# Four buffers ahead of the experts' output, and the next stage's first weight units in quarters

## The chip, the cores and the metric

One core of a Trainium2 chip runs the whole model of this case in one launch. TensorE (PE) multiplies matrices and loads their stationary side (PEld); VectorE (DVE), ScalarE (ACT) and GpSimd (POOL) work on whole tiles beside it; SyncE (SP) issues most DMAs. The metric is the device time of one launch in microseconds, the median over several runs. A second number, the span, is the time from the first to the last instruction in the one execution that was profiled.

## The reference, cut to what matters

Two models in a row over 256 tokens of width 1024. The part around the change is the experts of the first model (`peer`): every token picks, with 8 heads, 16 of 16384 experts each, weighs them by a softmax, and sums rows of `v`:

```python
    u_sel = jnp.take(u_tab, idx, axis=0)
    h = jnp.einsum('bthkd,btd->bthk', u_sel, xb)
    a = (jax.nn.gelu(h.astype(jnp.float32)) * g).astype(xb.dtype)
    return jnp.einsum('bthk,bthkd->btd', a, jnp.take(v_tab, idx, axis=0))
```

What follows is the first layer of the second model: `z = gelu(h @ w_in + b_in)`, whose value half is the stage called SV in the kernel. All of it is in fp32.

## The kernel before, in words

A product in fp32 is made of three products of fp32r parts: ACT copies an operand into a **high part** (rounded), DVE or POOL subtracts it from the original and leaves the **low part** in place of the original, and PE adds high x high, low x high and high x low. So each loaded tile passes through ACT, then DVE or POOL, then PE, and each hand-over is a semaphore that counts.

The experts are not gathered for most tokens: the kernel multiplies all of them. 192 of the 256 tokens (DENSE) go through all 128 key tiles (N_KEYS) of 128 experts each, with the gate of unpicked experts zero. The last 64 tokens (SPARSE) take only their picked rows of `v`, by an indirect DMA.

**Hidden stage.** For every tile t of `u` (1024 columns, a ring of 8 raw buffers, `rows_raw`) ACT makes the high part (`rows_hi`, two buffers, L1848), POOL or, for every fourth tile from 48 on, DVE makes the low part (L3168, L2647), and PE fills one of three banks (`hidden`, L916 to L939). ACT applies the Gelu two tiles later. From tile 42 on a tile is "wide" (both parts of x in one pass). The gates of four tokens at a time come out of a **gate group**: one-hot tables on DVE, weights on ACT, four matmuls on PE (L962) ahead of certain tiles (GATE_TILE, 48 groups from tile 44 to 122), and on DVE `gates_into_table` (L2671 to L2676). A hidden tile that comes after its tokens' gates is multiplied into the table by POOL, `hidden_into_table` (L3176), called in POOL's program order three tiles behind the low part of tile t; it waits for the hidden tile and for the gates that it needs (`GATES_FIRST`). ACT computes an Exp for the gates at tile EXP_TILE, which needs another function table than the Gelu. SP stores the sparse tokens' hidden values in DRAM after each round of 8 tiles, and ACT waits for an earlier store before it writes over their buffers.

**Output stage.** For every tile t of `v` (the same ring of 8 raw buffers, loaded by SP as PE gives tile t-8 free): ACT makes the high part (L1927), and for each pair of tiles the high parts of the activations, `a_hi`, and a copy for the low ones (L1915, L1916); DVE makes v's low part (L2719) and the activations' low part, `a_lo` (L2713); PE makes ten matmuls of 512 columns (`output`, L989 to L998) into four open banks, high parts first, and those that need v's low part last. There are two buffers of v's high part and two of pairs, so ACT waits for `rows_used` of tile t-2. In between, DVE adds 64 gathered rows, weighted, for the sparse tokens (`selected_sum`, L2709, at the tiles SUM_TILE from 15 to 120, about three in five tiles): two banks in PSUM hold that sum. POOL fetches these rows by indirect DMA in a ring of three (`fetch_rows`, L3197), each after the sum three before, and the sparse hidden values, 64 small ones in bursts of 8 (`fetch_hidden`, L3190). The order of every engine is written out by hand; nothing is planned at run time.

While the stage runs, SP loads the next stage's five first weight units into table space that is used up. ACT makes the high parts of the first two units (SV and SV + 1) whole, ahead of the rounds of tiles 112 and 120 (`units_ahead`, L1728), and POOL their low parts in quarters at tiles 120 to 127 (`unit_lo_piece`, L3153), each behind a wait for that tile's v high part.

Of the kernel before, what the change touches and what calls it, by code (L numbers as in the profile page):

```python
# [6 lines left out]
P = 128  # L7
D = 1024
KT = D // P
SEQ = 256  # L10
# [149 lines left out]
def build(nc, d_x, d_const, d_param, d_rows, d_ring, d_k12, d_u, d_v, d_up, d_down, d_brow, d_final, d_out, upto=99):  # L160
# [151 lines left out]
    key1_parts = lambda b: hot[b][:, 1:3, :, :]  # L312
    a_hi = [view(f"a_hi{i}", w, [2, DENSE], F32R) for i, w in enumerate((ROWS_AT, XT_AT))]
    a_hi_f = [t[:, :, :].bitcast(F32) for t in a_hi]
    a_lo = [view(f"a_lo{i}", w, [2, SEQ], F32R) for i, w in enumerate((EXTRA_AT + D, XT_AT + 2 * DENSE))]
    assert ROWS_AT + 2 * DENSE <= MASKS_AT and 2 * DENSE + 2 * SEQ <= D
# [235 lines left out]
    with nc.Block() as block:  # L552
# [3 lines left out]
        def _(pe):  # L556
# [422 lines left out]
            def output(i, q, places=whole_tile, first=False, last=False):  # L979

                t = i * ROWS_RING + q

                hi, lo = (w[q // 2 % 2][:, q % 2, :] for w in (a_hi, a_lo))
                first_hi, first_lo, both = hi[:, 0:P], lo[:, 0:P], lo[:, P:2 * P]
                pe.wait_ge(S("v_hi_ready"), t + 1)
                pe.wait_ge(S("a_hi_ready"), t + (2 - q % 2))
                for c, h in places:
                    if c == 0:
                        mm(out_bank(0, h), first_hi, half_rows(rows_hi[q % 2], h), start=first, stop=False, skip_group_check=True)  # L989
                pe.wait_ge(S("a_lo_ready"), i * (ROWS_RING // 2) + (q // 2 + 1))  # L990
                for c, h in places:
                    if c == 0:
                        mm(out_bank(0, h), first_lo, half_rows(rows_hi[q % 2], h), start=False, stop=False, skip_group_check=True)
                    else:
                        mm(out_bank(1, h), both, half_rows(rows_hi[q % 2], h), start=first, stop=False, skip_group_check=True)
# [676 lines left out]
        def _(act):  # L1672
# [240 lines left out]
            def activations_hi(t, p):  # L1913

                A(a_hi[p % 2][:, :, :], table[:, bass.ds(t, 2), 0:DENSE], ACT.Copy).then_inc(S("a_hi_ready"), 1)  # L1915
                A(a_lo[p % 2][:, :, DENSE:], table[:, bass.ds(t, 2), P:DENSE], ACT.Copy).then_inc(S("a_hi_ready"), 1)  # L1916

            def output_round(i, first=False, last=False):

                for q in range(ROWS_RING):  # L1920
                    t = i * ROWS_RING + q
                    act.wait_ge(S(f"u{q}_loaded"), i * 16 + 16 * (N_KEYS // ROWS_RING + 1))
                    if first and q < 2:
                        act.wait_ge(S("hidden_filled"), N_KEYS + q - 1)
                    else:
                        act.wait_ge(S("rows_used"), t - 1)
                    A(rows_hi[q % 2][:, :], rows_raw[q][:, :], ACT.Copy).then_inc(S("v_hi_ready"), 1)  # L1927
                    if first and q == 0:
# [12 lines left out]
                    if q % 2 and not (last and q == ROWS_RING - 1):  # L1941
                        activations_hi(t + 1, (q + 1) // 2)

            output_round(0, True)
            with act.Fori(1, N_KEYS // ROWS_RING - 2) as i:
                output_round(i)
            for n in range(2):
                if upto >= 5:
                    units_ahead(UNIT_AT["SV"] + n)
                output_round(N_KEYS // ROWS_RING - 2 + n, last=n == 1)  # L1950
            if upto < 5:
# [290 lines left out]
        def _(ve):  # L2242
# [468 lines left out]
            def activations_lo(p):  # L2711
                ve.wait_ge(S("a_hi_ready"), 2 * p + 1)
                V.tensor_tensor(a_lo[p % 2][:, :, 0:DENSE], table[:, 2 * p:2 * p + 2, 0:DENSE], a_hi_f[p % 2], ALU.subtract).then_inc(S("a_lo_ready"), 1)  # L2713

            activations_lo(0)
            for t in range(N_KEYS):
                q = t % ROWS_RING
                ve.wait_ge(S("v_hi_ready"), t + 1)
                V.tensor_tensor(rows_lo[q][:, :], rows_raw[q][:, :], rows_hi_f[q % 2], ALU.subtract).then_inc(S("v_lo_ready"), 1)  # L2719
                if t % 2 and t + 1 < N_KEYS:  # L2720
# [412 lines left out]
        def _(g):  # L3133
# [66 lines left out]
            rows_tile = [SUM_TILE[0] - 6] * GATHER_RING + SUM_TILE[0:PICKED - GATHER_RING]  # L3200
            for e in range(N_KEYS - 3, N_KEYS):
                hidden_into_table(e)
            for t in range(N_KEYS):
# [245 lines left out]
```

## Time and profile before

| | |
|---|---|
| median of 3 runs | 1665.07 us (1663.89 to 1665.68) |
| the profiled execution | 1667.08 us, its span 1665.1 us |
| granted TensorE clock | 0.999 of full speed over the span |
| busy: PE / PEld | 1626.6 us (98%) / 1419.4 us (85%) |
| busy: DVE / ACT / POOL | 1102.4 (66%) / 1045.5 (63%) / 1082.8 us (65%) |
| DMA | 330.36 MB, mean 198 GB/s |
| hidden stage, first to last tile on PE | about 290 to 687 us |
| output stage, first to last tile on PE | 687.5 to 991.6 us |

PE is busy almost throughout, but the mean over the program hides two kinds of stretch: some where PE alone sets the pace, and some where DVE, POOL and the DMA engines are nearly as full as PE and each late hand-over leaves a gap. Times in the views are microseconds from the start of the span; "idle before <- X" says what ended an engine's idle time.

### The profile page before, as it was taken

Reading aid. Unit: us, or ns where it says so; the run is one execution under the profiler, and the core shown is the slowest. Engines: PE = TensorE matmul, PEld = TensorE weight load, DVE = VectorE, ACT = ScalarE, POOL = GpSimd, SP = SyncE. Lnnn points to the kernel's source line nnn. Section 1 sums busy time; section 2 is a strip of 40 time slices with the busy share of each in tenths; the row PEclk is TensorE's granted clock in tenths of the full one; section 3 lists DMA queues with packets and bytes.
Section 4 is the critical chain, followed back from the end, with each engine's and each line's share of the span. In section 5 each row is a group of like instructions: output and inputs, shape, how many; then the busy total and the mean of one; then the engine's idle time right before and its main releaser. Section 6 shows DMA issues by size and latency. Waiting matters only on the chain.

```text
span 1665.1 us, 30339 instructions
## 1 busy us (share of the span) xinstructions
PE 1626.6 (98%) x11334; PEld 1419.4 (85%) x11334; DVE 1102.4 (66%) x1971; ACT 1045.5 (63%) x1910; POOL 1082.8 (65%) x506
## 2 busy tenths in 40 slices
PE   8999999999999999999999999999999999999998
PEld 6888889999888888878787769888888889888887
DVE  5324232997687787579999986455557976755555
ACT  5558653545888888655565657666558845265655
POOL 6974776788767777786776337656567462736463
PEclk9999999999999999999999999999999999999999
DMA  8543444466555555799999945455553411255551
GB/s 311 194 160 127 152 177 177 140 197 185 182 183 180 176 178 174 219 317 359 354 378 404 411 184 177 183 206 193 186 172 122 171 27 57 76 203 191 188 191 73
DMA packets 96116, 330.36 MB, mean 198 GB/s; under 512 B 32928, under 2 KB 33456, under 8 KB 78592
## 3 DMA queue, kind: packets, MB, share of 16 engines
q1 hardware_dynamic: 84544, 295.06, 51.6%
q0 software_dynamic: 11312, 33.68, 5.4%
q8 instruction: 74, 1.21, 0.3%
q14 instruction: 42, 0.34, 0.1%
q10 hardware_dynamic: 144, 0.07, 0.0%
HBM read 322.47 MB, written 5.24 MB: 197 GB/s over the span
## 4 chain that ended last, share of the span: by engine, by line
PE 76%; POOL 7%; DVE 6%; DMA 5%; issue 3%; ACT 3%; DVEq 0%; SPq 0%; ACTq 0%; POOLq 0%
PE bank L1118 8%; PE bank L933 8%; PE bank L1139 7%; PE bank L939 7%; PE bank L1122 4%; PE bank L1262 4%; POOL stat L3190 4%; PE bank L675 4%; PE bank L681 4%; PE bank L676 4%; DMA gathered<-in_v,picked_row 2%; PE bank L935 2%; PE bank L936 2%; PE bank L704 2%; POOL gathered L3197 2%
## 5 line engine op out<-in xcount | busy, mean ns | idle before, releaser
L3153 POOL TENSOR_TENSOR unit_lo<-unit_raw,unit_hi 128x2048 fp32r<-128x2048 f32 (+1 forms) x86 | 336.2, 3930 | 153.0 <-ACT unit_hi L1728 126.2
L3168 POOL TENSOR_TENSOR rows_lo<-rows_raw,rows_hi 128x1024 fp32r<-128x1024 f32 x108 | 261.5, 2423 | 48.6 <-ACT rows_hi L1848 48.5
L3234 POOL TENSOR_TENSOR up_lo<-up_raw,up_hi 128x2048 fp32r<-128x2048 f32 x22 | 111.3, 5060 | 160.7 <-ACT up_hi L2009 126.5
L1927 ACT ACTIVATE rows_hi<-rows_raw 128x1024 fp32r<-128x1024 f32 x128 | 135.9, 1062 | 123.5 <-PE bank L998 115.2
L1728 ACT ACTIVATE unit_hi<-unit_raw 128x2048 fp32r<-128x2048 f32 x70 | 134.0, 1919 | 66.8 <-PE bank L681 36.8
L2719 DVE TENSOR_TENSOR rows_lo<-rows_raw,rows_hi 128x1024 fp32r<-128x1024 f32 x128 | 160.1, 1256 | 23.5 <-ACT rows_hi L1927 23.2
L933 PE MATMUL bank<-x_lo_hi,rows_hi 128*128 128x512 f32 x688 | 172.3, 392 | 0.0
L1848 ACT ACTIVATE rows_hi<-rows_raw 128x1024 fp32r<-128x1024 f32 x128 | 135.2, 1057 | 53.1 <-PE bank L939 53.0
L1118 PE MATMUL bank<-x_lo_hi,up_hi 128*128 128x512 f32 x640 | 159.8, 392 | 0.1
L939 PEld LDWEIGHTS bank<-x_lo_hi,rows_lo 128*128 128x128 f32 x1024 | 136.0, 191 | 12.5 <-POOL rows_lo L3168 6.8
L939 PE MATMUL bank<-x_lo_hi,rows_lo 128*128 128x256 f32 x1024 | 144.4, 284 | 2.0 <-POOL rows_lo L3168 1.8
L933 PEld LDWEIGHTS bank<-x_lo_hi,rows_hi 128*128 128x128 f32 x688 | 123.7, 189 | 22.1
L3197 POOL DMA_INDIRECT gathered<-in_v,picked_row x64 | 92.3, 1443 | 68.1 <-DVE bank L2709 57.2
L1118 PEld LDWEIGHTS bank<-x_lo_hi,up_hi 128*128 128x128 f32 x640 | 116.2, 189 | 21.8 <-issue 0.3
L2024 ACT ACTIVATE acc<-bank,param 128x256 f32<-128x256 f32 x88 | 49.7, 565 | 101.8 <-DVE bank L2830 101.8
L3238 POOL TENSOR_TENSOR down_lo<-down_raw,down_hi 128x2048 fp32r<-128x2048 f32 x22 | 101.6, 4617 | 8.9 <-ACT down_hi L2013 8.9
L3190 POOL DMA_INDIRECT stat<-kept_hidden,picked_place x64 | 85.4, 1334 | 23.7 <-issue 19.2
L1122 PEld LDWEIGHTS bank<-x_lo_hi,up_lo 128*128 128x128 f32 x640 | 87.3, 190 | 6.2
L1122 PE MATMUL bank<-x_lo_hi,up_lo 128*128 128x256 f32 x640 | 89.2, 282 | 0.0
L998 PE MATMUL bank<-rows_lo,a_hi 128*128 128x512 f32 x256 | 81.1, 397 | 7.3 <-DVE rows_lo L2719 7.1
L2832 DVE SCALAR_TENSOR_TENSOR acc<-bank,param,acc 128x255 f32<-128x255 f32 x88 | 42.5, 483 | 68.8 <-ACT acc L2024 68.8
L2709 DVE SCALAR_TENSOR_TENSOR bank<-gathered,stat,bank 128x1024 f32<-128x1024 f32 x63 | 81.0, 1285 | 7.8 <-DMA gathered<-in_v,picked_row 7.5
(516 smaller groups left out, 4231.4 us busy)
## 6 DMA issues: line engine op xcount, KB each, us to landing
unit_raw<-in_ring SPq DMA_DIRECT2D x69, 1024.0 KB, 4.9
rows_raw<-in_u SPq DMA_DIRECT2D x128, 512.0 KB, 3.8
rows_raw<-in_v SPq DMA_DIRECT2D x128, 512.0 KB, 6.5
up_raw<-in_up SPq DMA_DIRECT2D x44, 1024.0 KB, 5.2
down_raw<-in_down SPq DMA_DIRECT2D x22, 1024.0 KB, 4.9
unit_raw<-in_ring SPq DMA_DIRECT2D x20, 256.0 KB, 3.5
kept_hidden<-sparse_act SPq DMA_DIRECT2D x16, 256.0 KB, 4.7
const<-in_const SPq DMA_DIRECT2D x1, 1792.0 KB, 14.5
```

Of the source, the lines that this page charges most:

```text
L933: mm(o[:, :], hi[:, k, :], x_both(k), start=k == 0, stop=False, skip_group_check=True)
L939: m = mm(o[:, SEQ:], lo[:, k, :], xu_hi[:, k, :], start=False, stop=k == KT - 1, skip_group_check=wide)
L1118: mm(o[:, :], tile(up_hi, k), x_both(k), start=k == 0, stop=False, skip_group_check=True)
L1122: t = mm(o[:, SEQ:], tile(lo, k), xf_hi[:, k, :], start=False, stop=k == KT - 1, skip_group_check=True)
L1728: A(hi_tile(h)[:, :], unit_raw[SLOT_OF[n]][:, :], ACT.Copy).then_inc(S("unit_hi_ready"), 1)
L1848: A(rows_hi[q % 2][:, :], rows_raw[q][:, :], ACT.Copy).then_inc(S("u_hi_ready"), 1)
L1927: A(rows_hi[q % 2][:, :], rows_raw[q][:, :], ACT.Copy).then_inc(S("v_hi_ready"), 1)
L2719: V.tensor_tensor(rows_lo[q][:, :], rows_raw[q][:, :], rows_hi_f[q % 2], ALU.subtract).then_inc(S("v_lo_ready"), 1)
L3153: return nc.gpsimd.tensor_tensor(unit_lo[SLOT_OF[n]][:, w], unit_raw[SLOT_OF[n]][:, w], hi, ALU.subtract)
L3168: nc.gpsimd.tensor_tensor(rows_lo[q][:, :], rows_raw[q][:, :], rows_hi_f[q % 2], ALU.subtract).then_inc(S("u_lo_by_gpsimd"), 1)
L3190: nc.gpsimd.indirect_dma_start(picked_h[:, n:n + 1], None, kept.rearrange("e p (t o) -> (e p t) o", o=1), bass.IndirectOffsetOnAxis(ap=pic ...
L3197: nc.gpsimd.indirect_dma_start(gathered[n % GATHER_RING][:, :], None, d_v.rearrange("a b d -> (a b) d"), bass.IndirectOffsetOnAxis(ap=pick ...
```

## The change

- In the output stage v's high parts get four buffers (two more where the one-hot tables of the hidden stage were) and the activations' pairs four (two more where the hidden activations were). ACT waits for `rows_used` of tile t-4 instead of t-2.
- The high parts of units SV and SV + 1 are made in quarters, one quarter behind each of the tiles 88, 90, 92, 94 and 98, 100, 102, 104 in ACT's order; the low parts in quarters behind tiles 96, 99, ... 117 in POOL's order, no longer at 120 to 127.
- In the hidden stage POOL multiplies a hidden tile into the table five tiles behind instead of three, and ACT's Exp comes at tile 36 instead of 34.

```diff
-EXP_TILE, PICK_TILE, GATES_FROM, WIDE_FROM = 34, 40, 42, 42
+UNIT_HI_TILE = [88, 90, 92, 94, 98, 100, 102, 104]
+UNIT_LO_TILE = [96, 99, 102, 105, 108, 111, 114, 117]
+EXP_TILE, PICK_TILE, GATES_FROM, WIDE_FROM = 36, 40, 42, 42
+TABLE_AFTER = 5
...
+    rows_hi += [view(f"rows_hi{2 + i}", HOT_AT + D * i, [D], F32R) for i in range(2)]
+    V_HI = len(rows_hi)
+    PAIR_W = 2 * DENSE + 2 * SEQ
+    a_hi = [view(f"a_hi{i}", w, [2, DENSE], F32R) for i, w in enumerate((ROWS_AT, XT_AT, FREE_AT, FREE_AT + PAIR_W))]
...
+            def unit_hi_piece(n, i):
+                n += UNIT_AT["SV"]
+                if i == 0:
+                    wait_loaded(act, n)
+                w = slice(i * UNIT_W // 4, (i + 1) * UNIT_W // 4)
+                t = A(hi_tile(SPLIT_UNITS.index(n))[:, w], unit_raw[SLOT_OF[n]][:, w], ACT.Copy)
+                if i == 3:
+                    t.then_inc(S("unit_hi_ready"), 1)
+                    made[0] += 1
...
-                    else:
-                        act.wait_ge(S("rows_used"), t - 1)
-                    A(rows_hi[q % 2][:, :], rows_raw[q][:, :], ACT.Copy).then_inc(S("v_hi_ready"), 1)
+                    elif not first or q >= V_HI:
+                        act.wait_ge(S("rows_used"), t - (V_HI - 1))
+                    A(rows_hi[q % V_HI][:, :], rows_raw[q][:, :], ACT.Copy).then_inc(S("v_hi_ready"), 1)
+                    if isinstance(t, int) and t in UNIT_HI_TILE and upto >= 5:
+                        unit_hi_piece(*divmod(UNIT_HI_TILE.index(t), 4))
...
-                if t - 3 >= MIXED_FROM:
-                    hidden_into_table(t - 3)
+                if t - TABLE_AFTER >= MIXED_FROM:
+                    hidden_into_table(t - TABLE_AFTER)
...
-                q = t - (N_KEYS - ROWS_RING)
-                if q >= 0:
+                if t in UNIT_LO_TILE:
+                    q = UNIT_LO_TILE.index(t)
                     n = UNIT_AT["SV"] + q // 4
                     g.wait_ge(S("v_hi_ready"), t + 1)
```

## Rows read from the trace of the kernel before

**Rows 1.** Output stage: stretch, its length; PE, PEld, DVE, ACT, POOL; clock, DMA, GB/s.

```profile
827.00:905.00 78.00, 78.00 (x345) 64.18 (x344) 73.28 (x75) 46.70 (x69) 55.79 (x44) 1.00 1.01 388
905.00:966.00 61.00, 59.61 (x259) 47.71 (x258) 55.30 (x57) 37.04 (x54) 22.61 (x15) 1.00 1.03 409
```

**Rows 2.** Timeline of PE, starts of hidden tiles 42, 102 to 105, 127: start, us.

```profile
420.14 0.63 PE L933 MATMUL bank<-x_lo_hi,rows_hi 128*128 128x512 f32 x2
...
607.29 2.00 PE L933 MATMUL bank<-x_lo_hi,rows_hi 128*128 128x512 f32 x8
...
610.09 2.00 PE L933 MATMUL bank<-x_lo_hi,rows_hi 128*128 128x512 f32 x8
...
613.36 2.00 PE L933 MATMUL bank<-x_lo_hi,rows_hi 128*128 128x512 f32 x8
...
617.52 0.86 PE L933 MATMUL bank<-x_lo_hi,rows_hi 128*128 128x512 f32 x3
...
684.74 0.63 PE L933 MATMUL bank<-x_lo_hi,rows_hi 128*128 128x512 f32 x2
```

**Rows 3.** Timeline of PE, starts of output tiles 0, 59, 77, 119 and 127.

```profile
687.53 0.63 PE L989 MATMUL bank<-rows_hi,a_hi 128*128 128x512 f32 x2
...
827.34 0.61 PE L989 MATMUL bank<-rows_hi,a_hi 128*128 128x512 f32 x2
...
868.13 0.62 PE L989 MATMUL bank<-rows_hi,a_hi 128*128 128x512 f32 x2
...
966.38 0.62 PE L989 MATMUL bank<-rows_hi,a_hi 128*128 128x512 f32 x2
...
988.33 0.40 PE L989 MATMUL bank<-rows_hi,a_hi 128*128 128x512 f32 x1
```

**Rows 4.** Waits, hidden stage (298 to 687 us): us in total, times, longest.

```profile
POOL table L3176 <- DVE table L2676: 56.2, 29, 4.9
...
PEld bank L939 <- POOL rows_lo L3168: 6.8, 15, 1.1
```

**Rows 5.** Timeline of POOL at hidden tiles 103 and 104; idle before in brackets.

```profile
613.08 0.50 POOL L3176 TENSOR_TENSOR table<-hidden_act,table 128x144 f32<-128x144 f32 x1 [4.19 <-DVE table L2676]
613.54 2.40 POOL L3168 TENSOR_TENSOR rows_lo<-rows_raw,rows_hi 128x1024 fp32r<-128x1024 f32 x1
```

**Rows 6.** Timeline of ACT ahead of the Gelu of tile 32.

```profile
395.95 1.28 ACT L1878 ACT_TABLE_LOAD   x1 [1.97 <-DMA kept_hidden<-sparse_act]
```

**Rows 7.** Timeline of PE, starts of hidden tiles 34 and 36.

```profile
395.38 0.28 PE L935 MATMUL bank<-x_lo_hi,rows_hi 128*128 128x256 f32 x1
...
402.22 0.28 PE L935 MATMUL bank<-x_lo_hi,rows_hi 128*128 128x256 f32 x1
```

**Rows 8.** Waits of DVE, output stage (687.5 to 992 us).

```profile
DVE rows_lo L2719 <- ACT rows_hi L1927: 23.2, 39, 1.6
DVE bank L2709 <- DMA gathered<-in_v,picked_row: 7.5, 8, 2.7
```

**Rows 9.** Timelines of POOL and DVE: the gather and the sum of tile 20.

```profile
728.43 1.29 POOL L3197 DMA_INDIRECT gathered<-in_v,picked_row  x1 [0.30 <-issue]
...
735.96 1.29 DVE L2709 SCALAR_TENSOR_TENSOR bank<-gathered,stat,bank 128x1024 f32<-128x1024 f32 x1 [2.71 <-DMA gathered<-in_v,picked_row]
```

**Rows 10.** Loads of v (tile rows_raw), and timeline of ACT at 930 us.

```profile
DMA to landing us min/median/max: 3.5/6.7/15.0
...
930.15 1.06 ACT L1927 ACTIVATE rows_hi<-rows_raw 128x1024 fp32r<-128x1024 f32 x1 [2.02 <-DMA rows_raw<-in_v]
```

**Rows 11.** Timeline of ACT ahead of tile 112.

```profile
947.21 1.90 ACT L1728 ACTIVATE unit_hi<-unit_raw 128x2048 fp32r<-128x2048 f32 x1
```

**Rows 12.** Timeline of POOL from 955 us; tile a_lo: min/median/max ns.

```profile
955.37 1.67 POOL L3197 DMA_INDIRECT gathered<-in_v,picked_row  x1 [4.41 <-DVE bank L2709]
...
968.88 7.46 POOL L3153 TENSOR_TENSOR unit_lo<-unit_raw,unit_hi 128x512 fp32r<-128x512 f32 x4 [7.83 <-ACT rows_hi L1927]
...
L2713 DVE TENSOR_TENSOR a_lo<-table,a_hi x64: 544/552/1651, 686.5 to 983.4; 128x384 fp32r<-128x384 f32 x64
```

More of the change, by code:

```diff
@@ L312, in build @@
     key1_parts = lambda b: hot[b][:, 1:3, :, :]
-    a_hi = [view(f"a_hi{i}", w, [2, DENSE], F32R) for i, w in enumerate((ROWS_AT, XT_AT))]
+    HOT_AT = FREE_AT + 2 * ROWS_RING * DENSE
+    rows_hi += [view(f"rows_hi{2 + i}", HOT_AT + D * i, [D], F32R) for i in range(2)]
+    rows_hi_f += [t[:, :].bitcast(F32) for t in rows_hi[2:]]
+    V_HI = len(rows_hi)
+    PAIR_W = 2 * DENSE + 2 * SEQ
+    a_hi = [view(f"a_hi{i}", w, [2, DENSE], F32R) for i, w in enumerate((ROWS_AT, XT_AT, FREE_AT, FREE_AT + PAIR_W))]
+    assert 2 * PAIR_W <= HOT_AT - FREE_AT
     a_hi_f = [t[:, :, :].bitcast(F32) for t in a_hi]
-    a_lo = [view(f"a_lo{i}", w, [2, SEQ], F32R) for i, w in enumerate((EXTRA_AT + D, XT_AT + 2 * DENSE))]
+    a_lo = [view(f"a_lo{i}", w, [2, SEQ], F32R) for i, w in enumerate((EXTRA_AT + D, XT_AT + 2 * DENSE, FREE_AT + 2 * DENSE, FREE_AT + PAIR_W + 2 * DENSE))]
     assert ROWS_AT + 2 * DENSE <= MASKS_AT and 2 * DENSE + 2 * SEQ <= D
@@ L981, in output @@
                 t = i * ROWS_RING + q
-                hi, lo = (w[q // 2 % 2][:, q % 2, :] for w in (a_hi, a_lo))
+                hi, lo = (w[q // 2][:, q % 2, :] for w in (a_hi, a_lo))
                 first_hi, first_lo, both = hi[:, 0:P], lo[:, 0:P], lo[:, P:2 * P]
@@ L988, in output @@
                     if c == 0:
-                        mm(out_bank(0, h), first_hi, half_rows(rows_hi[q % 2], h), start=first, stop=False, skip_group_check=True)
+                        mm(out_bank(0, h), first_hi, half_rows(rows_hi[q % V_HI], h), start=first, stop=False, skip_group_check=True)
                 pe.wait_ge(S("a_lo_ready"), i * (ROWS_RING // 2) + (q // 2 + 1))
@@ L992, in output @@
                     if c == 0:
-                        mm(out_bank(0, h), first_lo, half_rows(rows_hi[q % 2], h), start=False, stop=False, skip_group_check=True)
+                        mm(out_bank(0, h), first_lo, half_rows(rows_hi[q % V_HI], h), start=False, stop=False, skip_group_check=True)
                     else:
-                        mm(out_bank(1, h), both, half_rows(rows_hi[q % 2], h), start=first, stop=False, skip_group_check=True)
+                        mm(out_bank(1, h), both, half_rows(rows_hi[q % V_HI], h), start=first, stop=False, skip_group_check=True)
                 pe.wait_ge(S("v_lo_ready"), t + 1)
@@ L1913, in activations_hi @@
             def activations_hi(t, p):
-                A(a_hi[p % 2][:, :, :], table[:, bass.ds(t, 2), 0:DENSE], ACT.Copy).then_inc(S("a_hi_ready"), 1)
-                A(a_lo[p % 2][:, :, DENSE:], table[:, bass.ds(t, 2), P:DENSE], ACT.Copy).then_inc(S("a_hi_ready"), 1)
+                A(a_hi[p][:, :, :], table[:, bass.ds(t, 2), 0:DENSE], ACT.Copy).then_inc(S("a_hi_ready"), 1)
+                A(a_lo[p][:, :, DENSE:], table[:, bass.ds(t, 2), P:DENSE], ACT.Copy).then_inc(S("a_hi_ready"), 1)
+            def unit_hi_piece(n, i):
[7 more added lines that the diff above has]
+                    made[0] += 1
             def output_round(i, first=False, last=False):
@@ L1941, in output_round @@
                     if q % 2 and not (last and q == ROWS_RING - 1):
-                        activations_hi(t + 1, (q + 1) // 2)
+                        activations_hi(t + 1, (q + 1) // 2 % (ROWS_RING // 2))
             output_round(0, True)
-            with act.Fori(1, N_KEYS // ROWS_RING - 2) as i:
+            by_loop = UNIT_HI_TILE[0] // ROWS_RING
+            with act.Fori(1, by_loop) as i:
                 output_round(i)
[L1947 to L1950, printed above, removed]
+            for i in range(by_loop, N_KEYS // ROWS_RING):
+                output_round(i, last=i == N_KEYS // ROWS_RING - 1)
             if upto < 5:
@@ L2712, in activations_lo @@
                 ve.wait_ge(S("a_hi_ready"), 2 * p + 1)
-                V.tensor_tensor(a_lo[p % 2][:, :, 0:DENSE], table[:, 2 * p:2 * p + 2, 0:DENSE], a_hi_f[p % 2], ALU.subtract).then_inc(S("a_lo_ready"), 1)
+                V.tensor_tensor(a_lo[p % len(a_lo)][:, :, 0:DENSE], table[:, 2 * p:2 * p + 2, 0:DENSE], a_hi_f[p % len(a_hi)], ALU.subtract).then_inc(S("a_lo_ready"), 1)
             activations_lo(0)
@@ L2718, in _ @@
                 ve.wait_ge(S("v_hi_ready"), t + 1)
-                V.tensor_tensor(rows_lo[q][:, :], rows_raw[q][:, :], rows_hi_f[q % 2], ALU.subtract).then_inc(S("v_lo_ready"), 1)
+                V.tensor_tensor(rows_lo[q][:, :], rows_raw[q][:, :], rows_hi_f[q % V_HI], ALU.subtract).then_inc(S("v_lo_ready"), 1)
                 if t % 2 and t + 1 < N_KEYS:
@@ L3200, in _ @@
             rows_tile = [SUM_TILE[0] - 6] * GATHER_RING + SUM_TILE[0:PICKED - GATHER_RING]
-            for e in range(N_KEYS - 3, N_KEYS):
+            for e in range(N_KEYS - TABLE_AFTER, N_KEYS):
                 hidden_into_table(e)
```

## The prediction

> **What bounds the kernel now.** Read first the busy time in stretches. In both experts' stages PE is busy nearly all the time, so a gain can only come from the gaps in PE's row of tiles. In the output stage DVE is close behind: 73.28 of 78.00 us (94%) between 827 and 905 us, and 55.30 of 61.00 (91%) between 905 and 966 [rows 1]. Read then the starts of the tiles on PE, because a tile has a fixed length and what exceeds it is a stall.
>
> Hidden stage (each of 128 key tiles against all tokens): a wide tile takes 610.09 - 607.29 = 2.80 us, and 613.36 - 610.09 = 3.27 where a gate group stands ahead of it [rows 2]. From tile 42 (420.14) to tile 127 (684.74) there are 85 such steps, 48 of them with a gate group: 37 x 2.80 + 48 x 3.27 = 260.6 us. It took 264.6, so 4.0 us are stalls. One of them stands in the rows: 613.36 to 617.52 is 4.16, 0.89 too long [rows 2].
>
> Output stage (v's tiles times the activations): the step is (868.13 - 827.34) / 18 = 2.266 us. Tile 0 to tile 59 took 139.81 us against 59 x 2.266 = 133.69: 6.1 us lost. Tile 77 to 119: 98.25 against 95.17: 3.1 lost. Tile 119 to 127: 21.95 against 18.13: 3.8 lost. In between nothing. Together 13.0 us [rows 3].
>
> **The change part by part.** The sum is made against the profiled execution's 1667.08 us (span 1665.1 and 2.0 around it), which lies 2.01 above the median of the runs.
>
> 1. *Five tiles instead of three between a hidden tile and its multiplication into the table.* No instruction is added: 86 multiplications on POOL move two tiles later in its order. POOL waited 56.2 us in 29 waits for DVE's table, and PE's weight loads waited 6.8 us in 15 places for the low parts that POOL makes [rows 4]. The two are one thing. At tile 103 POOL came to a multiplication that needs gates which DVE had only at 613.0; it waited 4.19 us, and the low part of tile 104, queued behind it, began at 613.54 instead of when its high part was ready [rows 5]. PE lost 0.89 us there. With two more tiles the gates asked for are those that DVE applied about two tiles (6 us) earlier, more than the longest wait of 4.9 [rows 4]. What is late next is ACT's high part, about 2 us ahead of this low part by the place of its instruction in ACT's order. Bounds: all 4.0 come back, or, if ACT is the next limit, none; below nothing by about 1 us, if the short multiplications now meet the low parts that DVE makes of every fourth tile. I take 3.9.
>
> 2. *The Exp from tile 34 to 36.* At tile 34 ACT loads the Exp table, then waits 1.97 us for the store of the kept activations and only then loads the Gelu table, 1.28 us [rows 6]. Tiles 34 to 36 took 402.22 - 395.38 = 6.84 us on PE instead of 2 x 2.88 (the step of the narrow tiles), so 1.1 are lost [rows 7]. Two tiles later the wait for the store comes without the loads behind it and the loads come without the wait. The two loads still cost ACT 2 x 1.28 us; laid in line from the end of its wait at 395.95, ACT's high parts end at 400.7 and 403.6 for tiles 36 and 37 and their low parts within 0.1 us of PE's need. I take 0.9 (0 to 1.1).
>
> 3. *Four buffers of v's high parts and of activation pairs.* ACT may begin tile t's high part when tile t-4 is done, no longer t-2: 4.5 us earlier. DVE waited 23.2 us in 39 waits for ACT; the other thing that it waits for is a gathered row, 7.5 us in 8 waits [rows 8]. Does the head start reach PE? DVE works in order: the weighted sum of tile 20 stands ahead of the low part of tile 21. It waited 2.71 us for a row whose gather POOL had issued at 728.43, with only 0.30 us of issue ahead of it: POOL was not waiting for DVE but working through its list [rows 9]. A DVE that arrives earlier waits longer, and PE loses the same 2.4 us at tiles 21 and 22. The later losses up to tile 58 follow bursts of the same list. So of the 6.1 us before tile 59 I take 0.3 (0 to 6.1).
> Between 77 and 119 the cause is mixed. DMA moves 409 GB/s at a share of 1.03 between 905 and 966, against 388 just before [rows 1]. A load of v lands after 6.7 us in the median and 15.0 at worst, and at 930.15 ACT had waited 2.02 us for one [rows 10]. A load is issued when its tile's buffer is free and is needed 7 tiles (15.9 us) later less ACT's 1.06, buffers of high parts or not, so the four buffers do nothing against a late load. They help where a late gather or a whole weight unit on ACT was the stall. I take 1.0 of the 3.1 (0 to 3.1).
>
> 4. *The weight units in quarters.* ACT made the high part of a unit in one piece of 1.90 us just ahead of tiles 112 and 120 [rows 11]; now eight quarters stand behind tiles 88 to 104, each at least 0.48 (a quarter) and at most 1.90. ACT is busy 37.04 of 61 us there [rows 1], and a head start, so I cost them at nothing; without the head start each would delay a high part by up to 0.6.
> POOL's eight low pieces move from tiles 120 to 127 to 96, 99 ... 117. In their old place they met DVE: four of them took 7.46 us, and one activations' low part took 1651 ns where the median is 552 [rows 12]. That is most of the 3.8 us lost from tile 119 on; I take 3.5 back (1.5 to 3.8), since DVE then has only low parts and two additions to X.
> In the new place each piece waits in POOL's queue for v's high part (early now) and for the unit's, made two tiles before; queued behind it is the next gather's issue, and DVE's sum waits for that. Price: from 0, where a piece runs beside a sum out of a PSUM bank, to 1.10 us of DVE (1651 - 552) each, 8.8 in all. DVE has some 9% idle and by tile 96 a head start of up to 4.5 us. Where two tiles lie between sums, POOL's gather issue (1.67) puts the piece's start near the next sum. I charge 0.5 [rows 12].
> The Trainium skill, SBUF — State Buffer, section "Who interferes with whom", says that a VectorE instruction with two SBUF inputs and a GpSimd instruction that reads SBUF exclude each other for the whole instruction, while one with at most one SBUF input does not contend. The trace agrees: 1651 against 552 ns [rows 12]. By the rule the new place, where DVE is busiest, is the worse one unless the pieces fall beside sums. Taken at its worst, every piece meeting a low part, it turns the term of 0.5 into 8.8 and the sum of 9.1 into 0.8.
>
> Sum: 3.9 + 0.9 + 0.3 + 1.0 + 3.5 - 0.5 = 9.1 us. 1667.08 - 9.1 = 1658.0, and 2.0 less for the median: 1656.0.
>
> **The rivals.**
> (a) *Slower: POOL's pieces break the ring of gathers.* Three gathered rows are in flight. From the issue at 728.43 to the sum at 735.96 a row took 7.5 us, and the sum 1.29 [rows 9], so three sums need at least 8.8 us. PE's pace gives 3 x 3.8 = 11.4 (64 sums over 107 tiles of 2.266). A piece ahead of a gather goes straight into that ring. For: the share of DMA above 1 in this very stretch, which makes rows land later [rows 1, 10]. Against: POOL waits for DVE ahead of a gather, 4.41 us once, which is room for a piece [rows 12]. If each piece costs its mean of 1.87 us (7.46 / 4), 15.0 in all, and the rest comes as forecast without the 0.5, then 9.6 - 15.0 = -5.4: 1670.5. It decides from 9.6 / 8 = 1.2 us a piece.
> (b) *Only the output stage gains.* ACT, not POOL's order, sets the low parts in the hidden stage, and its stalls stay: 9.1 - 4.8 = 4.3, 1660.8. For: ACT's queue is the next in line. Against: the waits lie exactly on POOL's multiplication.
> (c) *Only the hidden stage gains*, as DMA and the pieces use up what the output stage saves: 4.8, 1660.3.
> (d) *All stalls go*, the early ones too, since a DVE ahead lets POOL issue earlier: 4.0 + 1.1 + 13.0 = 18.1, 1647.0. Against: POOL's issues without a wait [rows 9].
> (e) The change doesn't do what it says: the head start is eaten by a load and nothing moves, 1665.1.
>
> **How the numbers follow.** Forecast 0.59 (its own range 1653 to 1659), (a) 0.05, (b) 0.12, (c) 0.13, (d) 0.08, (e) 0.03. A measurement of this kernel tells about 0.2%, 3.3 us, from no change. Faster (below 1661.7) are the forecast, (d) and most of (b) and (c), which end 1 us inside the bound: 0.85. The same: (e) and the rest of (b) and (c): 0.10. Slower: (a), 0.05. The range of 1650.5 to 1662 leaves out (d), (a), (e) and some edges.
>
> **What would show it.** Step 1: POOL's wait for DVE's table falls from 56 us to a few, PE's loads wait under 2 us for POOL, tile 42 to 127 takes 260 to 261 us. Step 2: tiles 34 to 38 at 2.88 each within 0.2. Step 3: DVE waits under 5 us for ACT; the stall near tile 21 stays at 2 us and more; ACT still waits for v's loads between tiles 100 and 115. Step 4: tiles 119 to 127 in about 18.4 us; some of DVE's low parts of 2.3 us now between tiles 96 and 118. I am wrong if tiles 96 to 119 take longer than before, if the hidden stage keeps its stalls, or if those before tile 59 go.

## The result, and the profile after

The changed kernel takes 1672.74 us in the median (1665.73 to 1678.48, 20 runs) where the kernel before, beside it, took 1668.01 (1663.80 to 1670.54, 20 runs): a ratio of 1.0028, 95% interval 1.0017 to 1.0038. It is slower by 4.7 us, 0.28%, which is above the 0.2% that a measurement of this kernel can tell. The forecast was 1656.0, its range 1650.5 to 1662. The profiled execution of after took 1675.1 us (span 1673.2) against the 1667.08 of before, 8.0 more, and the trace says where.

Timeline of PE after: the starts of hidden tiles 35, 36, 42 and 127, and of output tiles 0, 59, 119 and 127 (start, us, engine, line). They answer to [rows 2, 3, 7].

```profile
398.35 0.28 PE L944 MATMUL bank<-x_lo_hi,rows_hi 128*128 128x256 f32 x1
...
401.23 0.28 PE L944 MATMUL bank<-x_lo_hi,rows_hi 128*128 128x256 f32 x1
...
419.15 0.63 PE L942 MATMUL bank<-x_lo_hi,rows_hi 128*128 128x512 f32 x2
...
679.62 1.09 PE L942 MATMUL bank<-x_lo_hi,rows_hi 128*128 128x512 f32 x4
...
682.42 0.63 PE L998 MATMUL bank<-rows_hi,a_hi 128*128 128x512 f32 x2
...
831.13 0.62 PE L998 MATMUL bank<-rows_hi,a_hi 128*128 128x512 f32 x2
...
978.63 0.61 PE L998 MATMUL bank<-rows_hi,a_hi 128*128 128x512 f32 x2
...
996.76 0.39 PE L998 MATMUL bank<-rows_hi,a_hi 128*128 128x512 f32 x1
```

The output stage begins 5.1 us earlier (682.42 against 687.53) and its tile 127 begins 8.4 us later (996.76 against 988.33). So the hidden stage gave all that was forecast, and the output stage lost 13.5 us: tiles 0 to 59 took 148.71 us instead of 139.81, 59 to 119 took 147.50 instead of 139.04, and only 119 to 127 gained, 18.13 instead of 21.95.

Waits of DVE in the output stage after (us in total, times, longest), to be held against [rows 8]:

```profile
DVE bank L2730 <- DMA gathered<-in_v,picked_row: 31.2, 13, 6.2
...
DVE rows_lo L2740 <- ACT rows_hi L1947: 6.2, 8, 1.1
```

The wait for ACT fell from 23.2 us to 6.2, as the change meant it to. The wait for gathered rows rose from 7.5 us to 31.2, and one of them is 6.2 us long. The gathers themselves are no slower: the median from their issue to landing is 7.6 us, and 8.0 before. So they are issued late. POOL issues them, between fetches of the hidden values that the sums need. Groups of POOL in the output stage, before and then after (engine, operation, count, busy us, mean ns, idle before):

```profile
L3190 POOL DMA_INDIRECT stat<-kept_hidden,picked_place x64 | 85.4, 1334 | 23.7 <-issue 19.2 <-DMA kept_hidden<-sparse_act 4.5
```

```profile
L3211 POOL DMA_INDIRECT stat<-kept_hidden,picked_place x64 | 98.4, 1537 | 22.7 <-issue 18.9 <-DMA kept_hidden<-sparse_act 3.4 <-DMA stat<-kept_hidden,picked_place 0.4
```

The same 64 fetches took 13 us more. Timelines of DVE and POOL after, from 742 us, in one of the bursts of fetches:

```profile
743.74 1.29 DVE L2730 SCALAR_TENSOR_TENSOR bank<-gathered,stat,bank 128x1024 f32<-128x1024 f32 x1
744.93 1.22 DVE L2740 TENSOR_TENSOR rows_lo<-rows_raw,rows_hi 128x1024 fp32r<-128x1024 f32 x1
744.95 3.62 POOL L3211 DMA_INDIRECT stat<-kept_hidden,picked_place  x1 [0.30 <-issue]
746.06 0.56 DVE L2734 TENSOR_TENSOR a_lo<-table,a_hi 128x384 fp32r<-128x384 f32 x1
746.53 1.22 DVE L2740 TENSOR_TENSOR rows_lo<-rows_raw,rows_hi 128x1024 fp32r<-128x1024 f32 x1
748.87 0.95 POOL L3218 DMA_INDIRECT gathered<-in_v,picked_row  x1 [0.30 <-issue]
```

An issue that meets nothing takes 0.94 to 0.95 us, as the last row. The one at 744.95 began 0.02 us after a low part and ended 0.8 us after DVE had finished a low part, an activations' low part and another low part without a gap. Seven issues of 3.62 us stand in the trace of after; the longest of before is 2.50. The gather behind such an issue starts 2.7 us late, in a burst several of them follow each other, and the ring has three rows. My theory from here was: *with the head start DVE runs its operations out of SBUF without the gaps in which it used to wait for ACT, POOL's issues are held in that time, gathers come late, and DVE's sum, then the low part behind it, then PE wait.*

A second loss is smaller. The pieces of POOL met DVE in all eight new places. Two of them, timelines of DVE and POOL after:

```profile
923.74 2.85 DVE L2740 TENSOR_TENSOR rows_lo<-rows_raw,rows_hi 128x1024 fp32r<-128x1024 f32 x1
924.19 1.30 POOL L3174 TENSOR_TENSOR unit_lo<-unit_raw,unit_hi 128x512 fp32r<-128x512 f32 x1
...
938.11 1.46 POOL L3174 TENSOR_TENSOR unit_lo<-unit_raw,unit_hi 128x512 fp32r<-128x512 f32 x1
938.33 1.66 DVE L2734 TENSOR_TENSOR a_lo<-table,a_hi 128x384 fp32r<-128x384 f32 x1
```

Three low parts took about 2.85 us (1.63 more than 1.22), two 2.12, three activations' low parts 1.65 instead of 0.55: 3 x 1.63 + 2 x 0.90 + 3 x 1.10 = 10.0 us of DVE. Tiles 96 to 119 took 57.77 us, 3.99 more than before's 53.78.

A third part of the loss is TensorE's own. Timeline of PE after around output tiles 52 to 54, and the busy time in stretches there (length; PE, PEld, DVE, ACT, POOL; granted clock, DMA share, GB/s):

```profile
809.30 0.61 PE L1004 MATMUL bank<-rows_hi,a_lo 128*128 128x512 f32 x2
813.87 1.22 PE L1007 MATMUL bank<-rows_lo,a_hi 128*128 128x512 f32 x2 [3.96 <-DVE rows_lo L2740]
814.89 1.05 PE L1007 MATMUL bank<-rows_lo,a_lo 128*128 128x512 f32 x2
...
819.77 0.62 PE L998 MATMUL bank<-rows_hi,a_hi 128*128 128x512 f32 x2
```

```profile
806.00:808.50 2.50, 2.50 (x13) 2.07 (x12) 0.91 (x2) 1.06 (x1) 1.95 (x2) 1.00 0.90 321
...
816.00:818.00 2.00, 2.00 (x6) 1.52 (x6) 2.00 (x3) 1.04 (x1) 1.11 (x1) 0.50 0.67 129
...
820.00:822.00 2.00, 2.00 (x10) 1.66 (x9) 2.00 (x3) 1.64 (x3) 0.97 (x1) 1.00 0.82 291
```

PE idled 3.96 us for a low part, and came back at a granted clock of 0.50, which is 1.2 of 2.4 GHz: two matmuls in 1.05 us instead of 0.62, until about 819.5. The 14 matmuls from 813.87 to 819.77 took 5.90 us, where ten take 2.266 at full clock: 2.7 us more. So this stall cost 2.7 us beyond its own length; those of before left the clock at 1.00. The same view over tiles 20 to 96, before and then after:

```profile
733.00:912.60 179.60, 175.26 (x761) 141.66 (x760) 162.57 (x167) 104.00 (x152) 127.04 (x95) 1.00 0.99 370
```

```profile
728.12:920.86 192.74, 178.41 (x762) 143.67 (x760) 161.49 (x166) 106.47 (x157) 139.29 (x94) 0.98 0.96 353
```

76 tiles of 2.266 us are 172.2. Before lost 7.4 us here: 4.3 idle and 3.1 as longer matmuls. After lost 20.5: 14.3 idle and 6.2 as longer matmuls, of which the half clock is 2.7. The 3.1 of before, at a clock of 1.00, are no matter of the clock: they lie at the edges of its stalls, where the trace counts the last matmul to its own end and not to the start of the next.

### The profile page after: what moved, and what is told of

Read it like the earlier page. It is cut to its first block, busy times and chain, and to the rows that moved or that the text cites. A ratio compares the mean times of both kernels' runs of the same rounds, so it can differ in the third digit from the quotient of the medians.

```text
span 1673.2 us, 30308 instructions
## 1 busy us (share of the span) xinstructions
PE 1627.5 (97%) x11334; PEld 1422.3 (85%) x11334; DVE 1106.3 (66%) x1971; ACT 1045.3 (62%) x1916; POOL 1089.4 (65%) x506
## 3 DMA queue, kind: packets, MB, share of 16 engines
q1 hardware_dynamic: 84544, 295.06, 51.5%
## 4 chain that ended last, share of the span: by engine, by line
PE 75%; POOL 7%; DVE 7%; DMA 5%; issue 4%; ACT 2%; DVEq 0%; SPq 0%; ACTq 0%; POOLq 0%
PE bank L942 9%; PE bank L1127 8%; PE bank L948 7%; PE bank L1148 7%; POOL stat L3211 5%; PE bank L1131 4%; PE bank L1271 4%; PE bank L684 4%; PE bank L690 4%; PE bank L685 4%; DMA gathered<-in_v,picked_row 3%; PE bank L945 2%; PE bank L944 2%; POOL gathered L3218 2%; DVE bank L2730 2%
## 5 line engine op out<-in xcount | busy, mean ns | idle before, releaser
L1737 ACT ACTIVATE unit_hi<-unit_raw 128x2048 fp32r<-128x2048 f32 x68 | 130.2, 1920 | 66.8 <-PE bank L690 36.8
L3218 POOL DMA_INDIRECT gathered<-in_v,picked_row x64 | 93.4, 1459 | 62.0 <-DVE bank L2730 51.5
L3211 POOL DMA_INDIRECT stat<-kept_hidden,picked_place x64 | 98.4, 1537 | 22.7 <-issue 18.9
L2730 DVE SCALAR_TENSOR_TENSOR bank<-gathered,stat,bank 128x1024 f32<-128x1024 f32 x63 | 80.9, 1284 | 31.6 <-DMA gathered<-in_v,picked_row 31.2
## 6 DMA issues: line engine op xcount, KB each, us to landing
const<-in_const SPq DMA_DIRECT2D x1, 1792.0 KB, 14.3
```

The costliest lines, as they stand in the source:

```text
L1737: A(hi_tile(h)[:, :], unit_raw[SLOT_OF[n]][:, :], ACT.Copy).then_inc(S("unit_hi_ready"), 1)
L3211: nc.gpsimd.indirect_dma_start(picked_h[:, n:n + 1], None, kept.rearrange("e p (t o) -> (e p t) o", o=1), bass.IndirectOffsetOnAxis(ap=pic ...
L3218: nc.gpsimd.indirect_dma_start(gathered[n % GATHER_RING][:, :], None, d_v.rearrange("a b d -> (a b) d"), bass.IndirectOffsetOnAxis(ap=pick ...
```

## The experiments

Each kernel was timed beside the kernel before. The table sums up what the trace of each shows; the "loss" is the time of output tiles 20 to 96 over 172.2 us, worked out from the starts of the tiles on PE, and "fetch" the mean of POOL's fetches of hidden values. e1 to e4, e5 to e8, e9 to e12, and e13 with e14 are four groups, each beside its own runs of before (medians 1667.94, 1666.41, 1666.71 and 1666.32 us), so between groups the ratios compare better than the times. A loss is read from a single execution: that of e4 was the fastest of its eleven (1655.68 us) and that of e10 the slowest of its ten (1665.01), so a few microseconds between two losses tell little.

```
                         time us   ratio to before (95%)     fetch ns  loss 20-96   96-119  119-127
before (profiled run)    1668.01   1                         1334       7.4         53.78   21.95
after                    1672.74   1.0028 (1.0017, 1.0038)   1537      20.5         57.77   18.13
e1_hidden_only           1660.35   0.9952 (0.9934, 0.9971)   1339       7.6         52.57   21.92
e2_no_head_start         1660.39   0.9958 (0.9940, 0.9975)   1312       4.2         58.34   18.14
e3_pieces_at_end         1667.49   0.9995 (0.9983, 1.0007)   1509      17.9         52.13   18.49
e4_late_head_start       1659.62   0.9954 (0.9940, 0.9969)   1299       3.1         53.65   20.33
e5_dve_paced             1665.72   1.0007 (0.9986, 1.0028)   1382       8.0         54.09   20.82
e6_no_late_fetches       1654.67   0.9931 (0.9907, 0.9955)   1384 x16   0.1         52.52   21.02
e7_fetches_spread        1666.73   0.9997 (0.9975, 1.0019)   1272      13.6         52.13   18.13
e8_spread_late_start     1664.31   0.9988 (0.9970, 1.0006)   1266      10.9         52.81   19.25
e9_sums_odd              1670.89   1.0026 (1.0013, 1.0039)   1383      17.2         53.15   20.05
e10_spread_six           1661.18   0.9966 (0.9955, 0.9978)   1393       7.5         52.74   21.61
e11_spread_six_late      1659.52   0.9946 (0.9926, 0.9966)   1277       5.0         53.34   21.00
e12_odd_late             1665.13   0.9987 (0.9973, 1.0000)   1305      11.1         53.59   20.78
e13_low_from_psum        1652.55   0.9915 (0.9894, 0.9937)   1016       0.1         53.94   18.19
e14_dve_old_pace         1659.83   0.9951 (0.9934, 0.9969)   1215       6.7         53.99   20.36
```

**The parts of the change, one by one: e1 to e4.**

e1: the kernel before with the two edits of the hidden stage alone.

```diff
-EXP_TILE, PICK_TILE, GATES_FROM, WIDE_FROM = 34, 40, 42, 42
+EXP_TILE, PICK_TILE, GATES_FROM, WIDE_FROM = 36, 40, 42, 42
-                if t - 3 >= MIXED_FROM:
-                    hidden_into_table(t - 3)
+                if t - 5 >= MIXED_FROM:
+                    hidden_into_table(t - 5)
-            for e in range(N_KEYS - 3, N_KEYS):
+            for e in range(N_KEYS - 5, N_KEYS):
```

> The kernel before with only the two edits of the hidden stage (TABLE_AFTER 5, Exp at tile 36). Theory (H: the head start holds POOL's issues of gathers, and POOL's pieces stop DVE; the hidden stage's gain is real): the last hidden tile starts 5 us earlier, output tiles 0 to 127 take 300.8 us as before, 5 us faster in all (0.997). Rival (S: what the hidden stage saves is lost again in the output stage, because that stage now starts at another moment against the loads): output tiles 0 to 127 take 304 us or more, time within 2 us of before.

The first output tile began at 682.50, 5.0 us earlier, and tiles 0 to 127 took 300.11 us against 300.80. The gain of the hidden stage is kept in the output stage; S falls. The median fell by 7.6 us against the runs beside it (by 4.8 to 11.0 within the interval), the profiled execution by 5.5 (1661.62 against 1667.08).

e2: the changed kernel without the head start.

```diff
-                    elif not first or q >= V_HI:
-                        act.wait_ge(S("rows_used"), t - (V_HI - 1))
+                    else:
+                        act.wait_ge(S("rows_used"), t - 1)
```

> The changed kernel, but ACT waits for tile t-2 again ahead of each high part (four buffers and quarters stay). H: no issue of POOL takes 3.62 us, DVE waits some 8 us for gathered rows instead of 31, tiles 0 to 95 take the 222.8 us of before instead of 236.2; the pieces still meet DVE, now without slack, so tiles 96 to 119 lose 6 to 10 us; tiles 119 to 127 in 18.4. In all 1662 to 1667. Rival (P: the pieces alone make the loss, the head start none): tiles 0 to 95 still take over 233 us, and the time stays at 1672.

This one edit is worth 12.4 us (1672.74 to 1660.39). No issue of 3.6 us is left, DVE waited 4.9 us for gathered rows, the loss of tiles 20 to 96 fell from 20.5 us to 4.2. P falls: the head start is the larger cause. The pieces are still dear where they stand, 58.34 us for tiles 96 to 119 against 52.57 in e1. The time is 1.6 us below the range that I gave.

e3: the changed kernel with POOL's pieces where they were.

```diff
-UNIT_LO_TILE = [96, 99, 102, 105, 108, 111, 114, 117]
+UNIT_LO_TILE = [120, 121, 122, 123, 124, 125, 126, 127]
```

> The changed kernel with only POOL's eight low pieces back at tiles 120 to 127 (ACT's quarters stay at 88 to 104, head start stays). H: DVE has no low part above 1.3 us before tile 120, tiles 96 to 119 take 54 to 55 us instead of 60, tiles 119 to 127 lose at most 2 us against the 3.8 of before, because DVE is ahead; tiles 0 to 95 still take 236. In all 4 to 6 us under the changed kernel, 1667 to 1669. P: with the pieces gone from 96 to 117 the whole loss goes, 1659 to 1661.

As H has it: 5.2 us under the changed kernel, tiles 96 to 119 in 52.13 us, the loss of 20 to 96 still 17.9. Tiles 119 to 127 took 18.49 us although the pieces met DVE there again: with the head start the end is nearly as good with the pieces as without them (18.13 in after).

e4: head start only from tile 96, pieces at the end.

```diff
+                    else:
+                        act.wait_ge(S("rows_used"), t - (V_HI - 1 if isinstance(t, int) and t >= 96 else 1))
```

> The changed kernel with the head start only from tile 96 on (after POOL's last fetch of a hidden value) and POOL's pieces at tiles 120 to 127. H: hidden stage 5 us less, tiles 0 to 95 as before (222.8), tiles 96 to 127 lose 1 to 3 us less than before: 1659 to 1662 (0.995 to 0.997), better than either kernel. P: the same as e3.

1659.62, better than either kernel, and level with e1 and e2 (their intervals overlap): of the change's parts only the hidden stage's two edits are worth something that these runs can tell. The loss of 3.1 us is that of its fastest execution, 3.9 us under the median; the expectation of e11 below reckons with 7 for it.

**What in the head start costs: e5 to e8**, each against e3 (or e4).

```diff
 e5: rows_lo of DVE
+                if t > 1:
+                    ve.wait_ge(S("rows_used"), t - 1)
 e6: POOL, with DVE's sums using the 16 values again
-                    if FETCH_TILE[n] == t:
+                    if FETCH_TILE[n] == t and n < 2 * BATCH:
 e7, e8: FETCH_TILE of the later fetches
-[SUM_TILE[n - n % BATCH - 2 * BATCH] + 2 + n % BATCH for n in range(2 * BATCH, PICKED)]
+[SUM_TILE[n - 2 * BATCH] + 1 for n in range(2 * BATCH, PICKED)]
```

> As e3_pieces_at_end, but DVE also waits for PE's tile t-2 ahead of the low part of tile t; ACT keeps its head start. Theory (D: it is DVE's running ahead that holds POOL's issues): the issues of 3.6 us go, tiles 0 to 96 take 222 to 224 us instead of e3's 235.8, and the time is 1656 to 1661. Rival (A: ACT's early high parts, or the loads of v that they follow, disturb the gathers): tiles 0 to 96 still take over 232, 1667.

Neither: the issues of 3.6 us went, and the loss fell from 17.9 to 8.0 us, of which 6.6 stand in one place (tiles 21 and 22, after a wait of 6.83 us for a gather), but the median is only 1.8 us under e3's, in runs from 1661.45 to 1674.21, and by the ratios (1.0007 against 0.9995) e5 is not faster at all. DVE may still begin a low part about 1.1 us earlier here than in the kernel before, where ACT's copy (1.06 us) lay between.

> As e3_pieces_at_end, but POOL issues only the first 16 of the 64 fetches of hidden values; the later sums use those 16 again, so the experts' output is another. The 48 issues of the bursts between tiles 17 and 90 are gone, the gathers all stay. D: gathers are then issued as soon as a sum frees their buffer, DVE waits under 8 us for gathered rows instead of 31, tiles 20 to 96 lose under 3 us against e3's 18: 1650 to 1655. Rival (G: the ring of three gathered rows is too short for a DVE that runs ahead, whatever POOL issues): the stalls stay within 4 us of e3's, 1663 and more.

1654.67, and tiles 20 to 96 took 172.33 us: nothing lost, at the full head start. G falls; without POOL's bursts the ring of three is long enough. Waits of DVE:

```profile
DVE rows_lo L2740 <- ACT rows_hi L1947: 17.2, 18, 3.6
DVE bank L2730 <- DMA gathered<-in_v,picked_row: 6.2, 5, 4.4
```

The gathers' issues are held all the same, even longer than in e3 (1758 ns in the mean against 1505), but POOL now has the time for it. Group of POOL's gathers:

```profile
L3218 POOL DMA_INDIRECT gathered<-in_v,picked_row x64 | 112.5, 1758 | 119.2 <-DVE bank L2730 117.3 <-issue 1.8
```

> As e3_pieces_at_end, but the 48 later fetches of hidden values stand one behind each gather (one for each sum, 3.8 us apart) instead of one for each tile in six bursts of eight. D: POOL has two issues for each sum and catches up before the next; tiles 20 to 96 lose 3 to 7 us instead of 18, 1653 to 1659, and issues of 3.6 us may stay without harm. G: as e3, 1667.

> As e4_late_head_start (head start from tile 96), with the fetches spread as in e7. D: the stalls that are left at tiles 22 to 33 and 95 shrink by 1 to 3 us, 1656 to 1659; G: no change against e4, 1659.6.

Both missed, e7 at 1666.73 and e8 at 1664.31, because I had made a new wait. Timeline of POOL in e7:

```profile
787.49 1.37 POOL L3211 DMA_INDIRECT stat<-kept_hidden,picked_place  x1 [4.88 <-DMA stat<-kept_hidden,picked_place]
789.17 3.62 POOL L3218 DMA_INDIRECT gathered<-in_v,picked_row  x1 [0.31 <-issue]
```

The first fetch of a batch waits until the batch before has landed. In bursts the pause between batches hides that. Spread evenly, the last fetch of one batch stood just ahead of the first of the next, POOL waited 4.88 us, and the gather queued behind was late and was then held itself, for 3.62 us: PE's tile 49 took 7.27 us. In e7 POOL lost 20.6 us in 5 such waits.

**The spread mended, and the order of DVE's operations: e9 to e12.**

```diff
 e10, e11: six sums for the eight fetches, two sums without
+[SUM_TILE[n - n % BATCH - 2 * BATCH + n % BATCH * 3 // 4] + 1 for n in range(2 * BATCH, PICKED)]
 e9, e12: a sum behind every odd tile
-    SUM_TILE = [15 + n * 107 // PICKED for n in range(PICKED)]
+    SUM_TILE = sorted(list(range(15, 121, 2)) + [16 + 10 * n for n in range(11)])
```

> As e3_pieces_at_end (full head start, fetches in bursts), but the 64 weighted sums stand behind every odd tile from 15 to 119 and 11 even ones, so that the three operations low part, activations' low part, low part never follow each other without a sum between. Theory (D: unbroken runs of DVE operations out of SBUF hold POOL's issues): no issue of 3.6 us is left and tiles 20 to 96 lose under 10 us instead of 18, 1658 to 1662. Rival (L: the length of POOL's list in a burst decides, however DVE's operations are ordered): the loss stays within 3 us of e3's 18, 1665 to 1669.

No issue of 3.6 us is left and the loss is 17.2 us all the same: D in this narrow form, that the unbroken three operations do it, falls. e12 shows that the new order of the sums costs by itself.

> As e4 (head start from tile 96 on, bursts), with the sums at odd tiles as in e9. D: DVE's gaps are there already, so little changes, 1657 to 1661. L: the same. If the order of sums alone harms (a sum each 4.5 us instead of 3.8 leaves gathers more time, the even extra ones less), over 1662.

1665.13 against e4's 1659.62, 5.5 us for the order of the sums, as its last sentence had it. Within that order the head start costs 5.8 us (e9 less e12), in the old one 7.9 (e3 less e4).

> As e3_pieces_at_end, with the eight fetches of each batch spread over six sums, which leaves two sums (7.6 us) before the next batch, so that POOL does not wait for the last batch to land as it did in e7 (4.9 us just ahead of the stall of 7.3 us). D and L: tiles 20 to 96 lose 3 to 8 us instead of 18, no stall above 4 us, 1655 to 1660. If spreading is no help at all, 1665 to 1668 as e7.

> As e10, with the head start only from tile 96 on. Compared with e4 (bursts, 1659.6): tiles 20 to 96 lose 0 to 4 us (e4: 7), 1656 to 1660. If the head start no longer harms once the fetches are spread, e10 and this one lie within 2 us.

With the fetches thinned out the loss under the full head start fell from 17.9 to 7.5 us and the time from 1667.49 to 1661.18 (ratios 0.9995 and 0.9966), just above the range. The longest tile of the stretch still took 4.20 us. Tile 122, outside the bursts, took 5.03 us, but it took 4.97 before, where POOL's pieces stand too. e11 lost 5.0 us, 1 more than expected, and lies 1.7 us from e10, so the head start no longer harms in a way that can be told. It is the crowd of issues and the head start together that cost.

**Holding, or only a long list: e13. DVE or ACT: e14.**

```diff
 e13, from tile 8 on: the low part's first input
-                V.tensor_tensor(rows_lo[q][:, :], rows_raw[q][:, :], rows_hi_f[q % V_HI], ALU.subtract).then_inc(S("v_lo_ready"), 1)
+                if t == ROWS_RING:
+                    ve.wait_ge(S("hidden_added"), N_KEYS - WIDE_FROM)
+                    ve.wait_ge(S("hidden_filled"), N_KEYS)
+                V.tensor_tensor(rows_lo[q][:, :], rows_raw[q][:, :] if t < ROWS_RING else banks[:, 0:1024], rows_hi_f[q % V_HI], ALU.subtract).then_inc(S("v_lo_ready"), 1)
 e14, from tile 8 on: what a low part waits for
-                ve.wait_ge(S("v_hi_ready"), t + 1)
+                ve.wait_ge(S("v_hi_ready"), t + 1 if t < ROWS_RING else min(t + 3, N_KEYS))
```

> As e3_pieces_at_end (head start from tile 0, bursts as in the changed kernel), but from tile 8 on the subtraction that makes the low part takes a PSUM bank in place of v's row as its first input, so it has one SBUF input instead of two; the low parts hold other numbers, the order and number of instructions is the same. Theory (D: it is DVE's instructions with two SBUF inputs, without gaps between them, that hold POOL's issues): the fetches' mean falls from 1.51 us to about 1.0, none above 1.7, DVE waits under 12 us for gathered rows instead of 29, tiles 20 to 96 lose under 6 us instead of 18, 1653 to 1660, although each low part takes some 0.06 us longer. Rival (L: the number of issues in a burst and the ring of three, at whatever length): the loss stays above 13 us, 1664 and more.

The lowest time and ratio of all, 1652.55 and 0.9915, half a microsecond under the range; one issue of 1.89 us stands against "none above 1.7". Group of POOL's fetches, and waits, from 682 to 997 us:

```profile
L3214 POOL DMA_INDIRECT stat<-kept_hidden,picked_place x64 | 65.0, 1016 | 23.1 <-issue 18.9 <-DMA kept_hidden<-sparse_act 2.8 <-DMA stat<-kept_hidden,picked_place 1.5
L3221 POOL DMA_INDIRECT gathered<-in_v,picked_row x64 | 60.3, 942 | 112.8 <-DVE bank L2730 108.0 <-issue 4.9
```

```profile
DVE rows_lo L2743 <- ACT rows_hi L1947: 25.9, 32, 4.2
```

The list of POOL is as long as in e3, DVE runs as many instructions in the same order and each takes the same (a low part 1220 ns in the mean), and yet every gather's issue took 0.94 us, POOL waited 108.0 us for DVE (51.5 in after), DVE never waited for a gathered row, and tiles 20 to 96 took 172.26 us. Apart from the wait at tile 8, all that differs is the low part's first input, which lies in PSUM instead of SBUF, and with it the numbers. So L falls and D stands in its general form: DVE's instructions with two SBUF inputs hold POOL's issues. e6 shows that the holding alone need not cost anything: there the gathers' issues were held and no time was lost, so POOL's list must be long as well. And the 7.4 us that before lost in these tiles are gone in both runs.

The Trainium skill, SBUF — State Buffer, section "Who interferes with whom", says that a VectorE instruction with two SBUF inputs contends with a GpSimd instruction that reads SBUF. The runs agree with it for an indirect DMA's issue, whose offsets lie in SBUF: 1509 ns with two inputs (e3), 1016 with one. The same section reports that `tensor_tensor`, the operation of the low part, did not stall a DMA in a test; for these indirect issues the measurement says otherwise, and it decides.

> As e3_pieces_at_end, but from tile 8 on DVE begins the low part of tile t only when ACT has the high part of tile t+2, which is the moment at which it could begin in the kernel before; ACT keeps its full head start. If DVE's running ahead is the cause (D or L): issues and stalls as in e4, tiles 20 to 96 lose 5 to 9 us, 1658 to 1662. If ACT's early high parts disturb something themselves (A): 1665 to 1669 as e3.

Fetches of 1215 ns in the mean, a loss of 6.7 us, 1659.83: ACT's head start, with four buffers, costs nothing when DVE keeps its old pace. A falls. Waits of DVE:

```profile
DVE rows_lo L2740 <- ACT rows_hi L1947: 26.8, 36, 4.6
DVE bank L2730 <- DMA gathered<-in_v,picked_row: 4.0, 5, 1.8
```

Compared with after, the wait has only changed its name: 26.8 us for ACT and 4.0 for gathers, where after has 6.2 and 31.2. In the first case DVE's idle time comes in gaps that POOL uses; in the second POOL is held first and DVE then waits for what POOL could not issue. e14 still loses about what before lost, so the old pace avoids the harm and does not bring the gain of e13.

What stays open: how much of a gap is enough. e5, which lets DVE begin about a microsecond earlier than e14, had fetches of 1382 ns and gained little; and e9 shows that the mean of an issue alone does not give the loss (1383 ns there too, but 17.2 us lost against 8.0). Nor is it shown when a held issue gets through: in the case at 744.95 it was held through a low part, an activations' low part and another low part, while other issues, such as one of 1.68 us at 928.06 in after, went through behind the first low part.

## Why the prediction was wrong, step by step

*The base.* The forecast started from 1665.07, the median of 3 runs; the 20 runs beside after gave 1668.01, so 2.9 of the 16.7 us between forecast and result are the base's. The other 13.8 are the change's: 9.1 us of gain were forecast and 4.7 of loss came.

1. *TABLE_AFTER* and 2. *Exp*: right in kind and size. Tile 42 to 127 took 679.62 - 419.15 = 260.47 us (forecast 260 to 261), tiles 34 to 36 took 2.88 each; the output stage began 5.1 us earlier against the 4.8 of the sum. POOL has no wait for DVE's table in the hidden stage any more [rows 4]; it waits for ACT's high parts there, as "what is late next" said:

```profile
POOL rows_lo L3189 <- ACT rows_hi L1857: 92.6, 96, 3.8
```

3. *The four buffers: the step that failed.* "A DVE that arrives earlier waits longer, and PE loses the same" was costed at a gain of 0.3 + 1.0 us. The head start cost 12.4 us beside the pieces in their new place (after against e2) and 7.9 beside the pieces at the end, for tiles 0 to 95 alone (e3 against e4, which keeps the head start from tile 96 on). I had read that POOL was "working through its list" [rows 9] and took the length of that list as given. It depends on DVE: of the 1.29 us of the issue in [rows 9] some 0.35 was already holding, as an issue that is not held takes 0.94. The bound was one-sided, 0 to a gain of 6.1, with "below nothing" left out for this step without a reason. The rule of the Trainium skill that I weighed for the eight pieces (SBUF — State Buffer, "Who interferes with whom") speaks of any GpSimd instruction that reads SBUF; the 128 indirect issues of the same stage were not put to it.

Of its signs, the first missed by little (DVE waits 6.2 us for ACT, forecast under 5). The second came as said, 2.1 us lost near tile 21 (tiles 21 and 22 took 3.27 and 3.38 us), but it told nothing of the larger stalls behind it: tile 52 took 7.36 us and tile 91 4.80. The third, ACT waiting for v's loads between tiles 100 and 115, did not come; waits of ACT there after (930 to 970 us):

```profile
ACT rows_hi L1947 <- PE bank L1007: 17.5, 16, 1.6
```

And one of the signs of being wrong came: tiles 96 to 119 took longer than before, 57.77 us instead of 53.78. The stretch at half the clock, 2.7 us, was in no term.

4. *The quarters.* The end came as forecast, 18.13 us for tiles 119 to 127 (forecast 18.4), and ACT's quarters cost nothing that is seen. But e3 has 18.49 with the pieces still there: either mends the end by itself, the pieces' absence (18.14 in e2, without a head start) or DVE's lead (e3). The pieces' new place was charged at 0.5 us and took 57.77 - 52.13 = 5.6 (after against e3, tiles 96 to 119), in the upper half of the 0 to 8.8 that the text gave. All eight met DVE, and not by chance: a gather's issue waits for a sum, is held to the end of the low part behind it, and the piece queued behind that issue then begins some 0.45 us into the next operation with two SBUF inputs, or 0.2 to 0.3 ahead of it.

Rival (a) named the pieces and the ring of gathers and gave 1670.5, close to the measured time by luck: it rests on the smaller of the two mechanisms, and with the pieces taken away (e3) the head start's loss remains. Rival (d) had DVE's lead let POOL issue earlier; it is the other way round.

## What to carry to other kernels

When an engine is freed from a wait, look at who used its pauses: the gaps of a nearly full engine can be the only time in which another one gets its work out, and removing a wait that was short and spread can bring back the same idle time in long pieces. Before costing a queue's list at a fixed length, check whether its entries' durations (min and max, not the mean) depend on what runs beside them. A transfer issued in bursts by an engine that another can hold should be thinned out or moved to where the other one is idle, with the waits between batches counted first.

## What the runs showed that I had not expected

- An indirect DMA's issue on POOL takes 0.94 us alone, up to 2.02 beside one low part, up to 3.62 beside three operations of DVE with two SBUF inputs, and 1.02 in the mean for the fetches (0.94 for gathers) when the low part has one. DVE is not stretched by it (a low part takes about 1.22 us beside it), whereas a subtraction of POOL out of SBUF stretches a low part to 2.85.
- After PE had idled 3.96 us for one low part, it ran at a granted clock of 0.50 for 5.6 us. Over tiles 20 to 96 PE's busy time was 178.41 us after, 175.26 before and 172.26 in e13, where PE never idled.
